# Second rotary attention of a three-block network: another order of scores, products and row statistics

### What does this kernel compute?

```python
s = jnp.einsum('bnqhgd,bnchd->bnhgqc', q, kb).astype(jnp.float32) * (d ** -0.5)
s = jnp.where(mask[None, :, None, None], s, -jnp.inf)
m = jnp.maximum(jnp.max(s, axis=-1, keepdims=True), sink)
e = jnp.exp(s - m)
pr = e / (jnp.sum(e, axis=-1, keepdims=True) + jnp.exp(sink - m))
o = jnp.einsum('bnhgqc,bnchd->bnqhgd', pr.astype(v.dtype), vb).reshape(B, S, Hq * d)
return o @ w_o
```

### What does the change do?

On TensorE the mask matmul of each bank comes first, and the scores are added to it; both blocks of a pair give one signal. The scores of pair s+4 are computed in the iteration of pair s, directly ahead of its product with v (those of pair s+2 were, between the two transposes). In pairs 4 and 6 the transposes of the rotated queries come first, and a piece follows them. The exponentials go to two regions `Es`, used by turns, instead of `Eb`. On VectorE `swa_max` handles a pair: the maximum of each block with the signal of its own, and one addition that prepares the arguments of the sinks' exponential; `swa_scale` handles a pair too. On ScalarE the sinks' exponential is one activation for a pair. The orders of ScalarE and VectorE are written anew, with the same ten half splits in other places.

```diff
+        Es = [region(first, 1024, "p (n c) -> p n c", n=4) for first in (8192, 2560)]
...
         for s in range(2 * N_A):
+            if s in (4, 6):
+                T_ORDER.append(f"1q1{s // 2 - 2}")
             T_ORDER.append(f"1A{s}")
-            if s in (5, 7):
-                T_ORDER.append(f"1q1{(s - 5) // 2}")
...
@@ ScalarE
                 def sink_exp(s):
-                    g, qt, r, i = SWA_BLOCKS[s]
-                    for j in range(2):
-                        hd = 8 * g + 4 * r + i + j
-                        ins = act.activation(sinkd[:, s, j:j + 1], sinks[:, hd:hd + 1], ACT.Exp, bias=nmax1[:, s, j:j + 1], scale=1.0)
-                    ins.then_inc(sinkexp_ready, 1)
+                    act.wait_ge(sink_arg, s // 2 + 1)
+                    v = sinkd[:, s:s + 2, :]
+                    act.activation(v, v, ACT.Exp).then_inc(sinkexp_ready, 2)
...
-                for s in range(2):
-                    swa_exp(s)
-                    sink_exp(s)
+                swa_exp(0)
+                swa_exp(1)
+                sink_exp(0)
                 for s in range(0, 2 * N_A, 2):
                     more = s + 2 < 2 * N_A
+                    if s:
+                        swa_hi(s - 2)
+                    if s in (4, 6):
+                        copy_qs(slice(4, 8), (s - 4) // 2)
+                    if more and s:
+                        swa_exp(s + 2)
                     copy_T(ATs[:, 0].rearrange("p k c -> p (k c)"), ps[:, TB, :])
-                    if s == 6:
-                        ple_proj(1, 1)
-                    elif s != 4:
-                        split_half()
+                    if more:
+                        if s == 0:
+                            swa_exp(s + 2)
+                        swa_exp(s + 3)
                     copy_T(ATs[:, 1].rearrange("p k c -> p (k c)"), ps[:, TB, :])
                     if more:
-                        for n in (s + 2, s + 3):
-                            swa_exp(n)
-                            sink_exp(n)
-                    else:
+                        sink_exp(s + 2)
+                    if s in (2, 4):
+                        ple_proj(1, s // 2 - 1)
+                    if s != 4 and more:
                         split_half()
-                    swa_hi(s)
-                    if s in (4, 6):
-                        copy_qs(slice(4, 8), (s - 4) // 2)
-                    if s == 4:
-                        ple_proj(1, 0)
-                    if s == 2:
-                        split_half()
+                swa_hi(2 * N_A - 2)
+                split_half(2)
                 ahead(U0["wo1"] + 2)
...
@@ VectorE
                 def swa_max(s):
-                    g, qt, r, i = SWA_BLOCKS[s]
-                    hd = 8 * g + 4 * r + i
-                    dve.wait_ge(s_ready, S_AT["1"] + s + 1)
-                    sc = ps[:, 6 + s % 2, :].rearrange("p (j c) -> p j c", j=2)
-                    settle(dve.tensor_reduce(nmax1[:, s], sc, AX.X, ALU.max, negate=True))
-                    dve.tensor_tensor(nmax1[:, s], nmax1[:, s], nsink[:, hd:hd + 2], ALU.min).then_inc(max_ready, 1)
+                    g, qt, _, i = SWA_BLOCKS[s]
+                    for n in (s, s + 1):
+                        dve.wait_ge(s_ready, S_AT["1"] + s + 2)
+                        v = nmax1[:, n, :]
+                        settle(dve.tensor_reduce(v, ps[:, 6 + n - s, :].rearrange("p (j c) -> p j c", j=2), AX.X, ALU.max, negate=True))
+                        dve.tensor_tensor(v, v, nsink4[:, g, n - s, i:i + 2], ALU.min).then_inc(max_ready, 1)
+                    dve.wait_ge(max_ready, S_AT["1"] + s + 2)
+                    dve.tensor_tensor(sinkd[:, s:s + 2, :], nmax1[:, s:s + 2, :], sink4[:, g, :, i:i + 2], ALU.add).then_inc(sink_arg, 1)
...
+                    dve.wait_ge(exp_ready, S_AT["1"] + s + 2)
+                    dve.wait_ge(sinkexp_ready, s + 2)
+                    settle(dve.tensor_tensor(esum1[:, s:s + 2, :], esum1[:, s:s + 2, :], sinkd[:, s:s + 2, :], ALU.add))
+                    settle(dve.reciprocal(rsum1[:, s:s + 2, :], esum1[:, s:s + 2, :]))
+                    for n in range(4):
+                        v = Es[s // 2 % 2][:, n, :]
+                        ins = dve.tensor_scalar(v, v, rsum1[:, s + n // 2, n % 2:n % 2 + 1], None, ALU.mult)
+                        if n % 2:
+                            ins.then_inc(scaled_e, 1)
...
                 swa_max(0)
-                swa_max(1)
                 split_half()
                 swa_scale(0)
-                swa_scale(1)
-                split_half()
                 for s in range(0, 2 * N_A, 2):
                     more = s + 2 < 2 * N_A
                     if more:
                         swa_max(s + 2)
-                        swa_max(s + 3)
-                        if s == 0:
-                            rope_cos(6, 0, *q2)
-                        elif s == 4:
-                            rope_cos(6, 1, *q2)
-                            rope_sin(6, 1, *q2)
-                        else:
-                            split_half()
+                    if s:
+                        swa_lo(s - 2)
+                    if s in (0, 2):
+                        rope_mul(6, s // 2, *q2)
+                    else:
+                        split_half()
+                    if more:
                         swa_scale(s + 2)
-                        swa_scale(s + 3)
-                    else:
-                        split_half(2)
                     if s == 0:
-                        rope_sin(6, 0, *q2)
-                        rope_add(6, 0, 8)
-                    if s == 4:
-                        rope_add(6, 1, 8)
-                    swa_lo(s)
-                    if s == 10:
                         split_half()
+                swa_lo(2 * N_A - 2)
+                split_half(2)
                 boundary(lambda t, hf: residual("wo1", U0["wo1"] + 3, t, hf), 4, second=(U0["wo1"] + 2,))
...
@@ TensorE
+                    for r in range(2):
+                        mm(pair[r][:, :, c:c + P], identb[:, :], maskb[:, qt, :].unsqueeze(1).broadcast_to([P, 2, P]), True, False)
                     for j in range(2):
                         for r in range(2):
                             rows_ = slice(r * HD, (r + 1) * HD)
-                            mm(pair[r][:, j, :], qS[rows_, 4 * g + i + j, qt * P:(qt + 1) * P], kT[rows_, g, :], j == 0, False)
-                    for r in range(2):
-                        mm(pair[r][:, :, c:c + P], identb[:, :], maskb[:, qt, :].unsqueeze(1).broadcast_to([P, 2, P]), False, True)\
-                            .then_inc(s_ready, 1)
+                            ins = mm(pair[r][:, j, :], qS[rows_, 4 * g + i + j, qt * P:(qt + 1) * P], kT[rows_, g, :], False, True)
+                    ins.then_inc(s_ready, 2)
...
                 q1_piece(1, 1)
+                scores1(2)
                 for s in range(0, 2 * N_A - 2, 2):
-                    probs_T1(s)
-                    scores1(s + 2)
-                    probs_T1(s + 1)
-                    piece1(s)
-                    pv1(s)
                     if s in (4, 6):
                         qk_T(6, "1q1", (s - 4) // 2, flat_tiles((s - 4) // 2, 4))
-                    piece1(s + 1)
+                        piece1(s)
+                        probs_T1(s)
+                        piece1(s + 1)
+                        probs_T1(s + 1)
+                    else:
+                        probs_T1(s)
+                        piece1(s)
+                        probs_T1(s + 1)
+                        piece1(s + 1)
+                    if s + 4 < 2 * N_A:
+                        scores1(s + 4)
+                    pv1(s)
```

More of the change, by code:

```diff
@@ L170, in three_layer_kernel @@
         esum = stat[:, 98:130].rearrange("p (b j) -> p b j", j=2)
+        nsink4 = nsink.rearrange("p (g r i) -> p g r i", g=2, r=2)
         rsum = stat[:, 130:162].rearrange("p (b j) -> p b j", j=2)
@@ L175, in three_layer_kernel @@
         sinkd = stat[:, 210:242].rearrange("p (b j) -> p b j", j=2)
+        sink4 = sinks[:, :].rearrange("p (g r i) -> p g r i", g=2, r=2)
         nmax1 = stat[:, 242:274].rearrange("p (b j) -> p b j", j=2)
@@ L296, in three_layer_kernel @@
         scaled_e = sem("scaled_e")
+        sink_arg = sem("sink_arg")
         dil_scaled = sem("dil_scaled")
@@ L999, in swa_exp @@
                     for j in range(2):
-                        ins = act.activation(Eb[:, s % 2, j, :], ps[:, 6 + s % 2, j * SEQ:(j + 1) * SEQ], ACT.Exp,
+                        ins = act.activation(Es[s // 2 % 2][:, 2 * (s % 2) + j, :], ps[:, 6 + s % 2, j * SEQ:(j + 1) * SEQ], ACT.Exp,
                                              bias=nmax1[:, s, j:j + 1], scale=1.0, accum_out=esum1[:, s, j:j + 1])
@@ L1657, in swa_max @@
                 def swa_max(s):
-                    g, qt, r, i = SWA_BLOCKS[s]
-                    hd = 8 * g + 4 * r + i
-                    dve.wait_ge(s_ready, S_AT["1"] + s + 1)
```

(11 more changed lines are left out.)

### What does the profiler show before the change?

The page is one execution under the profiler, slowest core; times in us unless marked ns, Lnnn a source line. Parts: engine busy times, 40 slices in busy tenths (PEclk is TensorE's granted clock), DMA queues, the critical chain, the costliest instruction groups (busy, mean ns, idle before and its releaser), DMA issues.

```text
span 1024.9 us, 15566 instructions
## 1 busy us (share of the span) xinstructions
PE 1016.4 (99%) x5912; PEld 871.5 (85%) x5912; DVE 778.0 (76%) x1104; ACT 609.6 (59%) x936; POOL 41.4 (4%) x78
## 2 busy tenths in 40 slices
PE   9999999999999999999999999999999999999997
PEld 7877888888888877788888888999899978888886
DVE  7987678988887887869988887866667667656654
ACT  6677766665657668667656556734444655444442
POOL 1000010000000000000000000500000000000000
PEclk9999999999999999999999999999999999999999
DMA  8633445655655551536665646555553356565541
GB/s 313 224 139 123 127 164 194 217 185 184 204 168 179 178 174 43 185 124 206 206 204 167 202 164 205 183 188 165 157 172 124 125 184 206 190 213 171 188 140 42
DMA packets 114639, 177.42 MB, mean 173 GB/s; under 512 B 3419, under 2 KB 85652, under 8 KB 114580
## 3 DMA queue, kind: packets, MB, share of 16 engines
q1 hardware_dynamic: 113316, 173.74, 51.4%
q10 hardware_dynamic: 1264, 2.88, 0.7%
HBM read 175.56 MB, written 1.05 MB: 172 GB/s over the span
## 4 chain that ended last, share of the span: by engine, by line
PE 98%; DVE 1%; DMA 0%; issue 0%; ACT 0%; POOL 0%; POOLq 0%; ACTq 0%
PE ps L1950 94%; PE ps L2058 1%; PE ps L2470 1%; PE ps L2104 1%; DMA raw<-in_diff_w_qkv 0%; PE ps L2612 0%; PE ps L2222 0%; PE ps L2543 0%; DVE h L1913 0%; PE ps L2242 0%; DVE wlo L1249 0%; DVE pp L1918 0%; DVE xs L1299 0%; PE ps L2187 0%; DVE whi L1510 0%
## 5 line engine op out<-in xcount | busy, mean ns | idle before, releaser
L1232 DVE TENSOR_TENSOR wlo<-raw,whi 128x2048 fp32r<-128x2048 f32 x147 | 335.4, 2288 | 72.9 <-ACT whi L642 72.7
L1950 PE MATMUL ps<-xs,whi 128*128 128x512 f32 (+1 forms) x1536 | 336.3, 352 | 0.0
L642 ACT ACTIVATE whi<-raw 128x2048 fp32r<-128x2048 f32 x147 | 279.2, 1909 | 41.0 <-PE ps L1950 30.5
L1950 PEld LDWEIGHTS ps<-xs,whi 128*128 128x128 f32 x1536 | 267.4, 189 | 39.3 <-issue 2.1
L1950 PE MATMUL ps<-xs,wlo 128*128 128x256 f32 x1248 | 202.4, 283 | 0.0
L1950 PE MATMUL ps<-whi,xs 128*128 128x512 f32 (+1 forms) x576 | 181.7, 392 | 0.2 <-issue 0.2
L1950 PEld LDWEIGHTS ps<-xs,wlo 128*128 128x128 f32 x1248 | 175.2, 191 | 2.9
L1950 PEld LDWEIGHTS ps<-whi,xs 128*128 128x128 f32 x576 | 106.7, 188 | 23.3 <-issue 2.3
L1950 PE MATMUL ps<-whi,ohi 128*128 128x512 f32 (+1 forms) x370 | 125.4, 397 | 0.0
L1950 PE MATMUL ps<-whi,olo 128*128 128x512 f32 (+1 forms) x370 | 122.5, 389 | 0.0
L1950 PE MATMUL ps<-wlo,ohi 128*128 128x512 f32 (+1 forms) x370 | 122.3, 389 | 0.0
(11 more groups left out here) (192 smaller groups left out, 962.0 us busy)
## 6 DMA issues: line engine op xcount, KB each, us to landing
raw<-in_ffn_w_up SPq DMA_DIRECT2D x44, 1024.0 KB, 5.1
raw<-in_w_in SPq DMA_DIRECT2D x23, 1024.0 KB, 5.3
raw<-in_ffn_w_down SPq DMA_DIRECT2D x22, 1024.0 KB, 4.9
raw<-in_w_mlp_in SPq DMA_DIRECT2D x16, 1024.0 KB, 5.4
raw<-in_w_mlp_out SPq DMA_DIRECT2D x16, 1024.0 KB, 4.9
raw<-in_diff_w_qkv SPq DMA_DIRECT2D x11, 1024.0 KB, 5.3
raw<-in_ple_w_gate SPq DMA_DIRECT2D x8, 1024.0 KB, 4.9
raw<-in_swa_w_qkv SPq DMA_DIRECT2D x6, 1024.0 KB, 5.2
```

The source lines that it names most:

```text
L642: act.activation(whi[:, u % RING, :], raw[:, u % RAW, :], ACT.Copy).then_inc(hi_ready, 1)
L1232: dve.tensor_tensor(wlo[:, u % RING, :], raw[:, u % RAW, :], whi[:, u % RING, :].bitcast(F32), ALU.subtract).then_inc(lo_ready, 1)
L1950: return pe.matmul(o, l, r, start=start, stop=stop, skip_group_check=True)
```

### How long did it take before?

| what | value |
|---|---|
| median of 3 runs | 1027.33 us (1026.88 to 1028.51) |
| span of the profiled execution | 1024.9 us |
| around the span, median less span | 2.4 us |
| PE busy over the span | 1016.4 us, 99% |
| PEld, DVE, ACT, POOL busy | 85%, 76%, 59%, 4% |
| DMA | 177.42 MB, mean 173 GB/s |

### What did the forecast say?

TensorE, never idle in the second attention, was taken as the bound: -0.5 own gain + 1.05 + 0.05 + 0.73 + 0.15 + 1.68 of waits = +3.1 us, so 1030.4 us, range 1027.7 to 1032.3.

### Did it help?

About level: a run takes 0.24% more time than it did.

The changed kernel takes 1029.83 us (median of 15 runs, 1029.15 to 1030.85) against 1027.33 us before (15 runs): ratio 1.0024, 95% interval 1.0017 to 1.0031, so 2.5 us slower (1.7 to 3.2). The forecast was 1030.4.

What follows compares the result with a forecast made beforehand.

Steps and rivals of the forecast that it cites:

- TensorE bound, nothing absorbs lateness: Second attention: TensorE is never idle, so lateness reaching it is paid in full; time saved on VectorE or ScalarE gains nothing.
- T(3): Transposes of block 3's probabilities, pair 2: wait for ScalarE's copy behind an exponential delayed by VectorE's late maximum, 1.05 us.
- T(9): Transposes of block 9's probabilities, pair 8: late by 0.73 us after a late sink exponential, scale and maximum.
- T(11) and T(13): Transposes of blocks 11 and 13, pairs 10 and 12: VectorE in time, copy 0.07 us late each, 0.15 together.
- The end: End of the stage: two half splits now stand ahead of the residual, making the first norm_T 1.68 us late.
- Pairs 4 and 6: No wait at the second transposes; exp(s+3) ends about when PE reaches the scores, 0.03 us each, 0.05 in all.
- TensorE's own term: PE's own instructions in pairs 4 to 14: -0.08 us for each of six joined score groups, -0.5 us.
- The even split of the price over four changes of shape: PE's tile-shape changes per pair, three instead of four at equal price: 6 x -0.24 = -1.4 us, whole sum 2.2.
- (1): Rival: only the stage's end waits, maxima in time in pairs 2 and 8; +1.4 us, 1028.7 us; chance 0.17.
- (2): Rival: only the loop waits, the last half splits are covered; +1.5 us, 1028.8 us; chance 0.07.
- (3): Rival: faster, a joined scores and product visit pays once, -2.9 us; 1024.7 us with 0.3 of waits; chance 0.07.
- (4): Rival: every release reaches PE some 0.25 us later than counted and T(8) waits too; +5, 1032.3 us; chance 0.13.

Runs made afterwards that it cites:

- e7: Kernel before, only the last unit's two half splits moved behind the last high part (ScalarE) and last low part (VectorE); 1028.63 us, ratio 1.0015.
- e3: Changed kernel with only VectorE's half split at the end of pair 0 moved to pair 4; 1028.99 us, ratio 1.0017 to the kernel before.
- e2: Changed kernel, in pairs 2, 8, 10 and 12 ScalarE copies T(s) before exp(s+2); 1028.08 us, ratio 1.0006 to the kernel before.
- e1: Changed kernel, last two half splits back between pair 14's copies (ScalarE) and ahead of the last low part (VectorE); 1027.68 us, ratio 1.0006.
- e4: Changed kernel with the edits of e1 and e2 together; 1026.33 us, ratio 0.9992 to the kernel before.
- e5: Kernel of e4 with only the mask matmuls put behind the scores, between scores and product; 1026.86 us, ratio 0.9998 to the kernel before.
- e6: Kernel before with only the mask matmuls put ahead of the score matmuls; 1027.07 us, ratio 1.0000.

### Why was the prediction right, by its steps?

**TensorE bound, nothing absorbs lateness.** Right, as far as the medians can tell. What a kernel's stretch is over that of the kernel before is found in its median within the interval: e7 +1.6 us for 1.64 in the trace, the changed kernel +2.5 for 2.85, e3 +1.8 for 1.98, e2 +0.9 for 0.94. The worst agreement is e1, +0.5 for 1.19.

**Waits.** Step by step, forecast and measured (start to start, less the same step in e4, which has no idle mark):
- T(3): 1.05, measured 386.42 - 383.57 - 1.88 = 0.97.
- T(9): 0.73, measured 406.39 - 403.85 - 1.88 = 0.66.
- T(11) and T(13): 0.15 together, measured 2 x 0.07 (410.69 to 412.64, 416.95 to 418.90; two of the three starts shown):

```profile
410.69 0.66 PE L2466 MATMUL ps<-tab,scr 128*128 128x128 f32 x4
412.64 0.66 PE L2466 MATMUL ps<-tab,scr 128*128 128x128 f32 x4
```

- The end: 1.68, measured 5.52 less 3.88 = 1.64.
- Pairs 4 and 6: 0.05 forecast, no idle mark of the kind; e4 has the same order there.

Their sum is 3.41 where 3.66 were forecast. The two largest causes were each shown by taking them out (e1, e2 with e3) and the end by putting it in alone (e7).

**Left out.** A group that has waited costs its successor something too: the transposes then last 0.66 and the next group starts about 0.07 later behind them, 0.28 for the four of pairs 2, 8, 10 and 12.

**TensorE's own term.** -0.5 forecast (-0.08 for each of six pairs), -0.71 in e4, which has one small lateness of its own: T(14) comes 1.19 behind the product's start where 1.02 is usual, and 0.04 of that is made good in the step behind it (1.85 instead of 1.89). PE has no idle mark there; I put it down to VectorE's scale, which begins 0.42 us behind the product's start in e4 (0.03 ahead of it in the changed kernel).

```profile
418.61 1.09 PE L1949 MATMUL ps<-scr 128*64 128x128 f32 x16
419.03 1.14 DVE L1682 TENSOR_SCALAR scr<-scr,stat 128x256 f32<-128x256 f32 x4
419.80 0.63 PE L2469 MATMUL ps<-tab,scr 128*128 128x128 f32 x4
```

So the term is about -0.71 - 0.17 + 0.04 = -0.84, and 3.41 + 0.28 - 0.84 = 2.85, as measured. The mask to scores step was taken as 0.23 + 0.17 = 0.40 and is 0.32 to 0.33; scores to product, which no row showed, is 1.06, at the value taken; product to transposes is 1.02 or 1.03; the transposes behind the product cost 0.07 to 0.08 more than those behind a piece, where 0.06 was taken. The even split of the price over four changes of shape, by which the Trainium skill's rule (TensorEngine Tiling (Array Packing), Key Properties: a change of tiling mode drains the array) would have given -1.4, is not what the runs show: one change less gave 0.09 a pair (e5 against e4), and e6, with as many changes as before, lost 0.07. The direction agrees with the rule; the price of a change, which the page does not give, isn't one number here.

**The sum.** +3.1 forecast, +2.85 in the stretch, +2.5 (1.7 to 3.2) in the medians. That it came so near is in part luck: the waits were taken 0.25 too long and TensorE's gain 0.34 too small, and the 0.28 left out made up for about half of that. Rivals: (1), only the end waits, is refuted by T(3) and T(9); (2), only the loop waits, by e7; (3), the joined visit pays once, by the 1.06 between scores and product and a gain of 0.8 where it needed 2.9; (4), later releases all over, by the sizes above: each wait is 0.01 to 0.08 under its forecast, not 0.25 over it, and T(8) did not wait (product to T(8) 403.85 - 402.83 = 1.02).

**What it means for the change.** TensorE's new order is worth 0.7 us when nothing waits, 0.5 of it from the scores beside the product. The hand-written orders around it cost 3.4, and 0.3 behind the waits. With two small edits (copy before the exponential, last splits under VectorE's idle time) it turns from 2.5 us slower into 0.7 to 0.9 us faster.

### What carries over to other kernels?

On a kernel whose matmul engine is never idle, judge a reordering by a timetable of the helpers' queues: for each thing the matmul engine waits for, list what stands ahead of it in its engine's queue, and start from the latest of those. Work that was free under an idle gap is not free behind a chain: at the stage's end two half splits of 2.28 us (428.20 to 430.48) cost 1.64, all but the 0.67 us that VectorE had idled ahead of the residual. A bank is to be freed before work that only a later step needs. When the gain sought is a tenth of a microsecond a pair, compare stretches of the trace that start behind the noisy beginning, and test the gain and the waits by separate kernels.

### What did the runs show of the hardware that I had not expected?

- The price of a change of tile shape depends on what stands behind it. Full-size transposes behind 64-row scores, behind the 64-column product, or behind a wait, last 0.66 us instead of 0.60 and hold up the next group by 0.06 to 0.08; with mask matmuls of bfloat16 between scores and transposes they last 0.60 (before: 1.93 from transposes to product, e6: 1.99).
- Going into 64-row matmuls costs less behind the bfloat16 mask (0.32 from the mask's start, 0.22 to 0.23 of it the mask) than behind transposes (0.53, of it the 0.36 that transposes take up to a piece, 402.81 to 403.17 before). But from transposes to the mask it is 0.44, 0.08 more than to a piece, so that the way from transposes over the mask into the scores costs what both steps cost before: 0.44 + 0.31 in e6, 0.53 + 0.23 in the earlier trace rows.
